# Sums of squares ahead of the output norm: group sums on VectorE and one ones-product per head group on TensorE

### What does this kernel compute?

```python
def rms_norm(x, g):
    xf = x.astype(jnp.float32)
    y = xf * lax.rsqrt(jnp.mean(xf * xf, axis=-1, keepdims=True) + EPS)
    return (y * g.astype(jnp.float32)).astype(x.dtype)

def merge_heads(oa, ob, ga, gb, w_out):
    return jnp.concatenate([rms_norm(oa, ga), rms_norm(ob, gb)], axis=-1) @ w_out

hp = x_prompt                                   # 1024 frames; x_sample: 8 streams of 16 frames
qa, ka, va, qb, kb, vb = project(rms_norm(hp, norm1_g[l]), w_in[l])
oa = attn_a_prompt(qa, ka, va, rel_bias[l])     # 8 heads of 64
ob = attn_b_prompt(qb, kb, vb, sinks[l])        # 8 query heads, 2 key heads
hp = hp + merge_heads(oa, ob, out_norm_a_g[l], out_norm_b_g[l], w_out[l])
hp = hp + peer_ffn(rms_norm(hp, norm2_g[l]), w_query[l], sub_keys[l], expert_u[l], expert_v[l])
```

### What does the change do?

For the prompt's blocks VectorE adds the four squared tiles of each head group into one, in place, in two additions: 128x256, then 128x128. The additions of group A stand behind the normalisation of pair 6, those of group B behind the copies of the next block's keys. TensorE then multiplies each group's sum by the ones in a single matmul, and does so behind the first output product instead of ahead of the last transpose. The sample's block keeps the four products per group.

```diff
+        sq_summed = sem("sq_summed")
...
+                def add_squares(t, g):
+                    dve.wait_ge(sq_ready, 2 * t + g + 1)
+                    ch.mark(dve.tensor_tensor(xn[:, 4 * g:4 * g + 2, :], xn[:, 4 * g:4 * g + 2, :], xn[:, 4 * g + 2:4 * g + 4, :], ALU.add))
+                    ch.settle()
+                    dve.tensor_tensor(xn[:, 4 * g, :], xn[:, 4 * g, :], xn[:, 4 * g + 1, :], ALU.add).then_inc(sq_summed, 1)
...
                         normalise(t, m)
+                        if m == 6:
+                            add_squares(t, 0)
                         if m < 7:
                             reduce(t, m + 1)
...
                     keys(t + 1)
+                    add_squares(t, 1)
                     out_rms(t)
...
                         mm.then_inc(qkT_psum, 1)
-                    if t:
-                        out_squares(t - 1)
                     tr(SSQ, 0, z[:, 3 * AW:Z_IN]).then_inc(qkT_psum, 1)
 
                 def out_squares(t):
                     for g in range(2):
+                        if t < NT_PROMPT:
+                            pe.wait_ge(sq_summed, 2 * t + g + 1)
+                            mm = pe.matmul(PS[:, SSQ, 2 * P + g:2 * P + g + 1], xn[:, 4 * g, :], ones, start=True, stop=True)
+                            continue
                         pe.wait_ge(sq_ready, 2 * t + g + 1)
                         for k in range(4):
-                            squares_of = xn if t < NT_PROMPT else sq_s
+                            squares_of = sq_s
                             mm = pe.matmul(PS[:, SSQ, 2 * P + g:2 * P + g + 1], squares_of[:, 4 * g + k, :], ones,
                                            start=(k == 0), stop=(k == 3))
                     mm.then_inc(ssq_psum, 1)
...
                     for i in range(3):
                         out_project(t, i)
+                        if i == 0:
+                            pe.wait_ge(kT_ready, 2 * t + 4)
+                            out_squares(t)
```

### What does the profiler show before the change?

The page is one execution under the profiler, slowest core; times in us unless marked ns, Lnnn a source line. Parts: engine busy times, 40 slices in busy tenths (PEclk is TensorE's granted clock), DMA queues, the critical chain, the costliest instruction groups (busy, mean ns, idle before and its releaser), DMA issues.

```text
span 3684.3 us, 48012 instructions
## 1 busy us (share of the span) xinstructions
PE 3158.2 (86%) x17895; PEld 1389.9 (38%) x17895; DVE 2311.1 (63%) x6107; ACT 719.1 (20%) x2373; POOL 1110.6 (30%) x1177
## 2 busy tenths in 40 slices
PE   6999999889888878988887898889788888977776
PEld 3545556634334324423432343344234334422222
DVE  1333343867757866775776677677667757765444
ACT  2434434311111111111111111111111111111111
POOL 0000000033333333333333333333333333333332
PEclk8999999799999999999999999999999999999999
DMA  5000114299999999999999999999999999999997
GB/s 217 24 29 23 35 34 169 91 401 421 421 421 419 418 414 417 413 414 420 415 414 420 416 414 415 417 418 416 412 417 416 416 416 418 413 414 420 419 418 326
DMA packets 192682, 1275.60 MB, mean 346 GB/s; under 512 B 21056, under 2 KB 24768, under 8 KB 44608
## 3 DMA queue, kind: packets, MB, share of 16 engines
q0 software_dynamic: 165888, 1208.03, 79.4%
q1 hardware_dynamic: 26560, 64.49, 4.9%
HBM read 1260.12 MB, written 12.32 MB: 345 GB/s over the span
## 4 chain that ended last, share of the span: by engine, by line
DMA 46%; PE 35%; DVE 9%; issue 5%; POOL 4%; ACT 1%; SPq 0%; DVEq 0%; POOLq 0%; ACTq 0%
DMA arena<-in_experts,arena 45%; PE PS L1353 10%; PE PS L1182 8%; PE PS L1367 7%; POOL arena L651 4%; DVE arena L976 4%; PE PS L1276 3%; PE PS L1166 2%; PE PS L1399 2%; PE PS L1265 1%; PE PS L1225 1%; DVE arena L1051 1%; DVE arena L1054 1%; DVE arena L1057 1%; PE PS L1205 0%
## 5 line engine op out<-in xcount | busy, mean ns | idle before, releaser
L1353 PE MATMUL PS<-arena 128*128 128x512 bf16 x6912 | 1655.6, 382 | 453.1 <-DVE arena L976 440.6
L976 DVE CUSTOM_DVE_ANT_0 arena<-arena,PS 128x1024 f32<-128x1024 f32 x1152 | 1396.2, 1221 | 871.7 <-DMA arena<-in_experts,arena 548.4
L651 POOL DMA_INDIRECT arena<-in_experts,arena x1152 | 1089.0, 945 | 1938.0 <-PE PS L1367 1572.7
L1353 PEld LDWEIGHTS PS<-arena 128*128 128x128 bf16 x6912 | 611.5, 98 | 1480.5 <-DVE arena L976 865.1
L1367 PE MATMUL PS<-arena 128*32 128x512 f32 x4608 | 558.8, 603 | 16.8 <-ACT arena L867 16.8
L861 ACT ACTIVATE arena<-arena 128x4 f32<-128x4 f32 x288 | 59.5, 207 | 2156.2 <-DVE arena L976 2137.0
L1182 PE MATMUL PS<-arena 128*128 128x512 f32 (+1 forms) x720 | 309.8, 567 | 13.9 <-DMA arena<-in_w_in 7.9
L1399 PEld LDWEIGHTS PS<-arena 128*128 128x128 f32 x2304 | 266.6, 192 | 101.5 <-issue 101.5
L1399 PE MATMUL PS<-arena 128*128 128x128 f32 x2304 | 289.7, 280 | 0.0
L867 ACT ACTIVATE arena<-arena 128x1 f32<-128x1 f32 x1152 | 245.5, 284 | 9.4
L1367 PEld LDWEIGHTS PS<-arena 128*32 128x32 f32 x4608 | 120.8, 109 | 313.9 <-issue 175.4
(11 more groups left out here) (124 smaller groups left out, 1526.8 us busy)
## 6 DMA issues: line engine op xcount, KB each, us to landing
arena<-in_experts,arena POOLq DMA_INDIRECT x1152
arena<-in_w_in SPq DMA_DIRECT2D x8, 1024.0 KB, 11.8
arena<-in_w_query SPq DMA_DIRECT2D x4, 2048.0 KB, 16.1
arena<-in_xT SPq DMA_DIRECT2D x9, 512.0 KB, 3.9
h_scratch<-arena SPq DMA_DIRECT2D x9, 512.0 KB, 2.9
arena<-h_scratch SPq DMA_DIRECT2D x9, 512.0 KB, 8.1
out<-arena SPq DMA_DIRECT2D x9, 512.0 KB
arena<-in_x_prompt SPq DMA_DIRECT2D x8, 512.0 KB, 3.5
```

The lines of the kernel that those rows point to most:

```text
L651: pool.indirect_dma_start(out=uv[r], out_offset=None, in_=experts, in_offset=bass.IndirectOffsetOnAxis(ap=expert_T[t % 2][:, tok:tok + 1], ...
L976: dve.tensor_tensor_reduce(uv[r][:, 0:D], uv[r][:, 0:D], xb(n), 1.0, 0.0, ALU.mult, ALU.add, a_dot[(n // 4) % 2][:, n % 4:n % 4 + 1]).then ...
L1353: mm = pe.matmul(PS[:, 2 + 2 * (n % 2) + c, :], pick[:, tok:tok + 1].broadcast_to([P, P]), parts[t % 2][k][:, 512 * c:512 * c + 512], star ...
```

### What were the times without the change?

| What | Value |
|---|---|
| time, median of 3 runs (lowest to highest) | 3682.72 us (3682.0 to 3683.6) |
| span of the profiled execution | 3684.3 us |
| busy, TensorE matmul / weight load | 3158.2 us (86%) / 1389.9 us (38%) |
| busy, VectorE / ScalarE / GpSimd | 2311.1 us (63%) / 719.1 us (20%) / 1110.6 us (30%) |
| the chain that ended last, by engine | DMA 46%, PE 35%, DVE 9%, issue 5%, POOL 4%, ACT 1% |
| the ones-products (L1205) on that chain | under 1% |

### Did it help?

New time over old: 0.9972, so close to no change.

| What | Before | After |
|---|---|---|
| time, median | 3684.39 us (8 runs, 3682.0 to 3688.15) | 3674.76 us (8 runs, 3673.69 to 3676.51) |
| ratio to before, 95% interval | | 0.9972 (0.9963 to 0.9982) |
| span of the profiled execution | 3684.3 us | 3671.9 us |

A forecast was written before the change was run, and what follows sets the result against it. The prediction took TensorE to bound the prompt stage, its boundary chain having no gap. Seven blocks at 1.26 us, with nothing from the last, sum to 8.8 us and give 3673.9 us; predicted 3674 us, range 3671 to 3679.

The forecast's parts named there:

- what a block gains: Per prompt block, eight matmuls (1.68 us) leave TensorE's chain and two (0.42 us) return, so 1.26 us goes.
- the last block: Last prompt block: the pair costs about 0.6 us, x2's transposes start only at about 616.0 us; no gain.
- a pair: One pair of VectorE's additions, estimated at 0.6 us.
- the 128x256 addition: First addition of a pair on VectorE: priced at 0.31 us from the scaling of the probabilities.
- cost nothing in seven blocks: First pair precedes the last score reduction while TensorE does projections; second pair's sums arrive about 459.4 us, before 461.5 us.
- GpSimd's addition: Rival at the block boundary: GpSimd's work holds up VectorE's second pair, TensorE waits about 0.7 us per block, 3678 us.
- The later norm: At the boundary the root-mean-square chain starts some 2 us later, leaving about 2.6 us of slack before the next scores.

### Why was the prediction right?

The prediction held in its direction, in its time (3674 us forecast, 3674.76 measured) and in its mechanism for seven of the eight blocks. Two of its terms were off: what a block gains was put 0.04 us too low, and the last block, put at nothing, lost 0.41 us. That the two nearly cancel is luck, and so is a part of the closeness of the times: the forecast was counted from 3682.72 us, the median of three executions, and over eight the kernel before took 3684.39 us. Gain against gain, it was 8.8 us forecast and 9.63 us measured, with an interval of 6.6 to 13.6 us.

**What bounds the boundary, and what leaves it.** The prediction said that TensorE alone carries the chain at the end of each prompt block, so six of eight ones-products taken off it give 1.26 us per block. The period between two block boundaries fell from 72.16 to 70.86 us, by 1.30 us. That is the main cause of the result: 7 x 1.30 = 9.1 us. It was shown by changing one thing at a time. With all eight products moved to the new place the period was 72.21 us and the time 3685.01 us against 3684.3 before; with two products left at the old place the boundary was only 0.29 us shorter, since TensorE waited for VectorE's additions. Only both together give the whole gain.

**The size per block.** The 1.26 us came from 6 x 0.21 us. The two products took 0.34 us instead of the 0.42 put down for them, the last transpose came 0.06 us cheaper behind the other twelve (1.57 us for thirteen instead of 1.46 + 0.17), and the output products, now cut in two, took 0.11 us more (3.44 + 6.97 instead of 10.30). 1.68 - 0.34 + 0.06 - 0.11 = 1.29 us.

**The additions.** The prediction priced a pair at 0.6 us. It is 0.66 us from the first addition to the work behind it. The step that missed is the price of the 128x256 addition: it took 0.42 us, and 0.45 us passed until the next one began. The prediction put 0.31 us for it, half of a row that holds two overlapping scalings of the same shape; each of them lasts 0.35 us, and a scaling reads one tensor and not two. The Trainium skill, in "VectorE: DVE Perf Modes", section "The TRN2 errata — SBUF-src ops pay a fixed extra latency per instruction", gives (N + 151) / 0.96 ns for a two-tensor addition in fp32, hence as an estimate 424 and 291 ns for N = 256 and 128; the trace agrees, with medians of 416 and 292 ns. The same page of the Trainium skill, under "Why `tensor_tensor` can't do 2×_2P or 4×", says that an operation on two tensors has no read port left to fetch a second element of the same tensor. The trace agrees: from 256 to 640 columns the scaling goes from 0.35 to 0.55 us, 0.5 ns a column, and from 128 to 256 columns the addition goes from 0.29 to 0.42 us, 1.0 ns a column.

**Where the additions land.** The prediction expected them to cost nothing in seven blocks. The kernel without them had a period of 70.87 us, the same. At the sixth of the eight boundaries, between 448 and 461 us, the second pair was done 2.4 us before TensorE came for it. GpSimd's addition, which the prediction named as a rival that would cost 0.7 us per block, began 1.1 us after the pair had ended there. At the third boundary it came only 0.2 us behind the pair, so this rival stayed away by a small margin.

**The later norm.** The prediction left about 2.6 us between the second residual and the next scores. It was 2.65 us.

**The last prompt block.** The prediction let it gain nothing: the pair would take 0.6 us and the later norm the rest. The parts are there: the pair pushed the weighing of pair 6 back by 0.66 us, and at the boundary the transposes of x2 waited 0.47 us for the norm and took 1.09 us on the chain instead of 0.87, 0.69 us together. What the prediction had no term for is TensorE's clock, which falls to half in this block. The thirteen transposes and the first output product took 6.66 us after, where the other boundaries have 5.01, 1.65 us more; before, the thirteen transposes took 2.82 us instead of 1.63, 1.19 us more, and the products behind them no more than elsewhere. So of the 1.29 us that a boundary gains, 0.69 went to the norm and 0.46 to the clock, and the block's own boundary kept 0.15 us (20.52 to 20.37 us from its transposes to the first query product). Ahead of it 0.56 us were lost (the last period shrank from 76.60 to 75.86 us, by 0.74 instead of 1.30): the pair's 0.66, less some 0.1 us by which the way from that weighing to the boundary was shorter. The block is a loss of 0.41 us. With it the sum is 9.09 - 0.41 = 8.68 us, where the prediction had 8.8.

**What stays open.** The medians differ by 9.63 us, 0.95 more than the prompt's part. The interval of 6.6 to 13.6 us holds both, and the executions of one kernel scatter by 3 to 7 us, so the 0.95 us are put down to nothing. The profiled executions differ by 12.4 us. Of that, 1.70 us lie ahead of the first boundary, which came at 109.51 us after, at 111.21 us before and between 110.6 and 111.1 us in the kernels of the experiments; and 2.02 us lie behind the prompt's part, where the five profiled kernels took from 3056.1 to 3058.5 us. Neither is shown to come from the change, and neither is in the sum.

### What carries over to other kernels?

Where one engine carries the chain without a gap, count what leaves it, and price it by the rows there: 1.3 us in each of seven blocks was 9 us of a kernel in which the same line held under 1% of the chain. Work handed to another engine pays in full only if its consumer comes late enough: here the same additions kept 0.29 us of the gain at the old place and 1.30 us behind one output product of 3.44 us. Look at the last pass of a loop by itself, since the work that hid such additions in the passes before it is missing there.

### What did the runs show of the hardware?

A product with a single column of ones is not cheap: 0.21 us each at the boundary, while an output product with 512 columns took 3.44 / 4 = 0.86 us. Both load a tile of 128x128 as weights, and each stands in the trace as two weight loads and two matmuls.

The trace of before shows VectorE held up by GpSimd. GpSimd's addition and VectorE's scaling of two values per partition, kernel before:

```profile
459.93 1.90 POOL L608 TENSOR_TENSOR arena<-arena 128x1024 f32<-128x1024 f32 x1 [70.27 <-DMA arena<-in_xT]
...
460.57 1.28 DVE L181 TENSOR_SCALAR arena<-arena 128x2 f32<-128x2 f32 x1 [0.37 <-ACT arena L728]
```

It took 1.28 us and ended at 461.85 us, with GpSimd's instruction at 461.83; after, where the norm starts behind GpSimd's work, it took 0.17 us. With the sums at the old place it took 1.69 us and again ended with GpSimd's instruction (460.51 and 460.49 us). The Trainium skill, in "SBUF — State Buffer", section "Who interferes with whom", says that the loser of the pair of ports that VectorE and GpSimd share is blocked for the whole instruction; this agrees. This wait was off the chain and explains nothing of the gain.

TensorE's granted clock falls in the last prompt block, and not at the same point in each kernel. Busy time by stretch, around the weighing of pair 6: the stretch, its length, the busy time (and instructions) of PE, PEld, DVE, ACT and POOL, the granted clock as a share of full speed, the DMA share and GB/s; the kernel before, the kernel after and the one without additions, one fence each:

```profile
600.00:603.00 3.00, 1.49 (x10) 1.16 (x11) 0.95 (x4) 1.46 (x7) 0.00 (x0) 0.64 0.95 311
```

```profile
590.00:593.00 3.00, 1.61 (x11) 1.28 (x12) 0.95 (x4) 1.33 (x7) 0.00 (x0) 0.76 1.02 387
```

```profile
590.00:593.00 3.00, 0.99 (x12) 0.82 (x12) 1.29 (x8) 1.71 (x7) 0.00 (x0) 1.00 0.92 285
```

In the stretch ahead of these TensorE had waited for more than half of the time in the first two (busy for 1.26 and 1.24 of 3 us); in the third it was busy for 1.77 us there and for 0.99 us in the stretch shown. With the sums at the old place it was busy for 1.25 us in such a stretch, and the next one still had 0.97 of the full clock. So what sets the moment of the fall is not shown. The level that all three then reach is 1.2 GHz, half of the full 2.4. How much work meets it differs. From the weighing of pair 6 to the boundary's transposes passed 3.75 us before, 3.64 us after and 2.89 us without additions; the thirteen transposes and the first output product behind them took 2.97 + 3.69 us after and 2.56 + 3.44 us without additions. These 0.75 and 0.66 us, with the pair's own 0.66 us, are within rounding the 2.06 us by which the prompt's part is shorter without additions. Over the 9 us from the start of the stretches shown, the mean granted clock was 0.62 before, 0.62 after and 0.81 without additions, and over the same 9 us as before it was 0.62 too in the kernel that only moved the eight products. Two kernels without additions met the low clock for as long as the kernel after, so the additions are not shown to set it; each kernel has one profiled execution, and the measured times (3674.60 and 3674.76 us) cannot tell.
